# Fifteen raw weight blocks and two split slots in place of thirteen and three

## The chip, the cores and the metric

The kernel runs on the eight cores of one Trainium2 chip. Every core runs the same program on its own share of the tokens, and no data passes between the cores. The metric is the device time of one launch in microseconds, that of the slowest core.

## The reference

The model is a small two-layer trunk. Layer one is a gated matrix memory (mLSTM) followed by a feed-forward part with a width-3 convolution; layer two is stick-breaking attention followed by the same kind of feed-forward part. Cut to what matters for the stage around the change, the feed-forward part is:

```python
def conv_ffn(x, g_norm, w_up, w_conv, b_conv, w_down, prev):
    u = rmsnorm(x, g_norm) @ w_up
    a, val = u[..., :D_FF], u[..., D_FF:]
    ext = jnp.concatenate([prev.astype(a.dtype), a], axis=1)
    acc = b_conv
    for i in range(CONV_WIDTH):
        acc = acc + w_conv[i] * ext[:, i:i + T]
    h = jax.nn.gelu(acc.astype(jnp.float32)) * val.astype(jnp.float32)
    return h.astype(x.dtype) @ w_down, ...
```

`D_MODEL` is 1024 and `D_FF` is 2816, so there are 22 tiles of 128 hidden channels. Everything is float32. The mLSTM layer projects the normed input to q, k, v, an output gate and gates with one wide weight; k and v are computed for 512 tokens on every core, everything else for 128 tokens.

## The kernel before

**Weights.** All weights come from HBM in blocks of 128 partitions x 1024 float32 (512 KB), in the order in which TensorE (PE) uses them. `wraw` is a ring of `NRAW` such blocks. SyncE (SP) issues one transfer for each block, in order (`load_blocks`, L531); before it reuses a place in the ring it waits until block b - `NRAW` is done with. Of an ordinary block that is the end of its matmuls, of a split block the end of its split.

**Split blocks.** Most blocks are multiplied as plain float32 (L624). In two places the weights are the moving operand of 128 x 512 products, and there each block is split into a rounded high half and the rest, so that three passes (the block's high half and rest by the input's high half, its high half by the input's rest) stand for the one float32 product: the 12 blocks of the k and v weights at the start (L669 to L671, 24 matmuls for a block), and the 22 down-projection blocks of the second feed-forward part (L913 to L915, 6 matmuls for a block). 34 blocks are split in all. ScalarE (ACT) writes the high half into `whi` (L946), then VectorE (DVE) writes the rest into `wlo` (L1183). `whi` and `wlo` are a ring of `NSP` pairs of slots. ACT waits, before it writes the pair of split s, until PE has multiplied split s - `NSP`:

```python
if s >= NSP:
    multiplied(act, SPLIT_BLOCKS[s - NSP])
a(whi[:, s % NSP, :], wraw[:, c % NRAW, :], ACT.Copy).then_inc(w_high, 1)
```

These lines and their DVE twin are called at fixed places of the written-out order of each engine (`split_until`), and every engine takes its instructions in that order.

**The second feed-forward part** (from about 343 us to the end) runs over f = 0 to 21. PE's order (`tiles_b`) is, in step f: the up-projection block "a" of tile f, the block "v" of tile f, then the down block of tile f - 3 (`DOWN_LAG`); after step 21 the down blocks 19, 20 and 21 follow directly. Iteration f of ACT and of DVE runs over f = 0 to 22 and has this order:

- ACT: split f - 1 (high half), then the gelu of tile f (L972), then the high half of the hidden tile f - 1 (`hb`, L1149).
- DVE: split f - 1 (low half), then the convolution of tile f (L1220 to L1235), which reads PE's result "a", then the hidden tile f - 1 = v times gelu (L1244).
- GpSimd (POOL): the gelu of tile f times the norm's root (L1549), then the low half of the hidden tile f - 1 (L1610). PE's down block f - 1 waits for that low half and for the split f - 1.

In iteration 0 the first split stands at the place of split f - 1, and iteration 1 has none. PE results lie in eight banks of PSUM; two of them hold the output through this stage, the other six go round, three steps deep.

After the last down block the output is squared and summed, scaled and stored.

Of the kernel before, what the change touches and what calls it, by code (L numbers as in the profile page):

```python
# [43 lines left out]
NB = OFF_UPB + 3 * FT  # L44
DOWN_LAG = 3
DOWN_GROUPS = ((0, 8), (8, 8), (16, 6))
NRAW, NSP = 13, 3
BANKS = 8
STAT_LAG = 2
NSQ = 3  # L50
# [1751 lines left out]
```

## Time and profile before

| what | value |
| --- | --- |
| median of 3 runs | 466.04 us (464.91 to 466.13) |
| time of the profiled execution | 465.41 us |
| its span (slowest core, core 4) | 463.4 us |
| spans of the eight cores | 459.8 to 463.4 us |
| PE busy | 438.2 us, 95% of the span, 3209 matmuls |
| DVE, ACT, POOL busy | 186.0, 136.9, 57.6 us (40%, 30%, 12%) |
| data moved | 110.57 MB, mean 239 GB/s |
| chain that ended last, by engine | PE 91%, DVE 3%, DMA 2%, ACT 1%, SP's queue 1%, issue 1% |

The profile is one execution of the program, on the slowest core. A line of it names a line of the kernel, an engine, an operation and its output and inputs by the names of the program's tiles. The idle time in front of an instruction is put down to what ended last before it. The profiled execution is 0.63 us faster than the median of the runs.

### The profile page before, as it was taken

The numbers are of one execution on the slowest core, as the hardware profiler recorded it, in microseconds if no ns is written. First come the engines' busy times: TensorE is split into PE (matmuls) and PEld (weight loads), VectorE is DVE, ScalarE is ACT, GpSimd is POOL, SyncE is SP. The second block draws the span as 40 slices with busy tenths as digits, with TensorE's granted clock in tenths as the row PEclk, the third lists the DMA queues.
The fourth block names the chain that finished last, engine by engine and source line by source line (L and its number), as shares of the span: only waits on it lengthen the run. The fifth ranks groups of instructions, "written<-read, shape, count | busy, mean of one in ns | idle before, by whom it ended". The sixth has DMA issues, their size and how long they took to land.

```text
span 463.4 us, 7918 instructions; the slowest of 8 cores (459.8 to 463.4 us)
## 1 busy us (share of the span) xinstructions
PE 438.2 (95%) x3209; PEld 400.9 (87%) x3209; DVE 186.0 (40%) x492; ACT 136.9 (30%) x271; POOL 57.6 (12%) x104
## 2 busy tenths in 40 slices
PE   0989999999999999999999999999999999999990
PEld 0766888799989999999999999856999999999970
DVE  6674724105351545444400010133146664664642
ACT  3655440330423311111111150052353333333341
POOL 6580000000000211111100000000002112112120
PEclk9999999889999999999999999999999999999997
DMA  7999241124658999998899999958599999999501
GB/s 207 330 321 297 75 138 45 47 60 130 210 193 262 260 314 341 327 315 277 272 288 288 297 306 293 316 202 255 184 222 317 312 316 309 327 319 313 201 0 57
DMA packets 32573, 110.57 MB, mean 239 GB/s; under 512 B 3704, under 2 KB 4984, under 8 KB 32528
## 3 DMA queue, kind: packets, MB, share of 16 engines
q1 hardware_dynamic: 31280, 106.24, 72.4%
q0 software_dynamic: 1248, 3.74, 2.9%
q8 instruction: 27, 0.44, 0.4%
q14 instruction: 18, 0.15, 0.1%
HBM read 108.08 MB, written 1.88 MB: 237 GB/s over the span
## 4 chain that ended last, share of the span: by engine, by line
PE 91%; DVE 3%; DMA 2%; ACT 1%; SPq 1%; issue 1%; POOL 0%; DVEq 0%; ACTq 0%
PE banks L624 59%; PE banks L669 4%; PE banks L670 4%; PE banks L671 4%; PE banks L649 3%; DMA wraw<-in_wk 2%; PE banks L913 2%; PE banks L914 2%; PE banks L915 2%; PE banks L598 1%; PE banks L735 1%; DVE xhl L1252 1%; PE banks L712 1%; PE banks L826 1%; PE banks L857 1%; DVE wlo L1183 1%
## 5 line engine op out<-in xcount | busy, mean ns | idle before, releaser
L624 PE MATMUL banks<-xn,wraw 128*128 128x128 f32 x1024 | 115.5, 275 | 0.0
L624 PEld LDWEIGHTS banks<-xn,wraw 128*128 128x128 f32 x1024 | 115.1, 192 | 0.1
L624 PEld LDWEIGHTS banks<-xq,wraw 128*128 128x128 f32 x832 | 95.9, 192 | 1.5
L624 PE MATMUL banks<-xq,wraw 128*128 128x128 f32 x832 | 96.4, 275 | 0.0
L1183 DVE TENSOR_TENSOR wlo<-wraw,whi 128x1024 fp32r<-128x1024 f32 x34 | 42.7, 1256 | 52.6 <-ACT whi L946 52.5
L669 PE MATMUL banks<-whi,xhl 128*128 128x512 f32 x96 | 41.3, 431 | 11.8 <-DVE wlo L1183 11.8
L946 ACT ACTIVATE whi<-wraw 128x1024 fp32r<-128x1024 f32 x34 | 35.8, 1054 | 20.6 <-PE banks L671 7.4
L670 PE MATMUL banks<-wlo,xhl 128*128 128x512 f32 x96 | 40.4, 421 | 0.0
L624 PE MATMUL banks<-hf,wraw 128*128 128x128 f32 x352 | 40.3, 275 | 0.0
L671 PE MATMUL banks<-whi,xhl 128*128 128x512 f32 x96 | 40.2, 419 | 0.0
L624 PEld LDWEIGHTS banks<-hf,wraw 128*128 128x128 f32 x352 | 39.8, 192 | 0.0
L669 PEld LDWEIGHTS banks<-whi,xhl 128*128 128x128 f32 x96 | 19.5, 204 | 17.7 <-issue 11.2
L1193 DVE TENSOR_TENSOR x<-banks,x 128x128 f32<-128x128 f32 x24 | 6.9, 291 | 62.5 <-PE banks L624 62.5
L972 ACT ACTIVATE gel<-acc,par 128x128 f32<-128x128 f32 x22 | 8.8, 401 | 66.3 <-DVE acc L1235 66.3
L972 ACT ACTIVATE gelb<-accb,par 128x128 f32<-128x128 f32 x22 | 8.9, 403 | 60.5 <-DVE accb L1235 60.5
L671 PEld LDWEIGHTS banks<-whi,xhl 128*128 128x128 f32 x96 | 19.5, 204 | 4.9
L670 PEld LDWEIGHTS banks<-wlo,xhl 128*128 128x128 f32 x96 | 19.5, 203 | 4.8 <-issue 0.2
L1549 POOL TENSOR_TENSOR gelb<-gelb,rstd 128x128 f32<-128x128 f32 x22 | 10.1, 458 | 88.0 <-ACT gelb L972 88.0
L965 ACT ACTIVATE xn<-x,par 128x128 f32<-128x128 f32 x16 | 6.4, 400 | 49.2 <-DVE x L1193 49.2
L1220 DVE TENSOR_TENSOR ext<-banks,rstd 128x128 f32<-128x128 f32 x22 | 6.4, 291 | 35.6 <-PE banks L624 35.5
L913 PE MATMUL banks<-whi,hb 128*128 128x512 f32 x44 | 19.2, 436 | 0.8 <-POOL hb L1610 0.8
L1549 POOL TENSOR_TENSOR gel<-gel,rstd 128x128 f32<-128x128 f32 x22 | 10.1, 458 | 67.3 <-ACT gel L972 67.3
(216 smaller groups left out, 508.4 us busy)
## 6 DMA issues: line engine op xcount, KB each, us to landing
wraw<-in_up SPq DMA_DIRECT2D x88, 512.0 KB, 6.2
wraw<-in_down SPq DMA_DIRECT2D x38, 512.0 KB, 5.5
wraw<-in_wv SPq DMA_DIRECT2D x8, 512.0 KB, 16.3
wraw<-in_wo SPq DMA_DIRECT2D x8, 512.0 KB, 4.4
wraw<-in_wout SPq DMA_DIRECT2D x8, 512.0 KB, 4.4
wraw<-in_wka SPq DMA_DIRECT2D x8, 512.0 KB, 5.2
wraw<-in_wqb SPq DMA_DIRECT2D x8, 512.0 KB, 5.4
wraw<-in_wva SPq DMA_DIRECT2D x8, 512.0 KB, 5.4
```

Source lines behind the costliest of these rows:

```text
L624: ins = mm(out, wraw[:, b % NRAW, k * P:(k + 1) * P], src[:, k0 + k, :], start=(first and k == 0), stop=(last and k == n - 1))
L649: ins = mm(out, xn[:, k, :], wraw[:, at % NRAW, kk * 512:(kk + 1) * 512], start=(k == 0), stop=(k == KT - 1))
L669: mm(outs[t], xhl[:, k, 0, toks], hi, start=(k == 0), stop=False)
L670: mm(outs[t], xhl[:, k, 0, toks], lo, start=False, stop=False)
L671: ins = mm(outs[t], xhl[:, k, 1, toks], hi, start=False, stop=(k == KT - 1))
L913: mm(y[c], hb[:, f, 0, :], hi, start=False, stop=False)
L914: mm(y[c], hb[:, f, 0, :], lo, start=False, stop=False)
L915: ins = mm(y[c], hb[:, f, 1, :], hi, start=False, stop=last)
L946: a(whi[:, s % NSP, :], wraw[:, c % NRAW, :], ACT.Copy).then_inc(w_high, 1)
L972: a(gel_[:, f % 2, :], acc_[:, f % 2, :], ACT.Gelu_apprx_tanh, bias=par[:, gelu_bias + f:gelu_bias + f + 1]).then_inc(gelu_ready, 1)
L1183: v.tensor_tensor(wlo[:, s % NSP, :], wraw[:, c % NRAW, :], fb(whi[:, s % NSP, :]), ALU.subtract).then_inc(w_split, 1)
L1549: g.tensor_tensor(t, t, rstd[:, 0:W], ALU.mult).then_inc(root_ready, 1)
```

## The change

One line of constants is changed. The ring of raw blocks grows by two blocks (8 KB of each partition), the two rings of split slots lose one slot each (4 KB each), so the space taken is the same. Every use of the two constants follows: the places in the rings, SP's wait on block b - `NRAW`, and ACT's wait on split s - `NSP`. No instruction is added or taken away, and the order of each engine stays.

```diff
-NRAW, NSP = 13, 3
+NRAW, NSP = 15, 2
```

## Rows read from the trace of the kernel before

**Rows 1.** The waits of PE, the whole list: us in total, times, longest.
```profile
PE banks L669 <- DVE wlo L1183: 11.8, 2, 10.6
PE banks L826 <- DVE qb L1430: 1.1, 1, 1.1
PE banks L913 <- POOL hb L1610: 0.8, 1, 0.8
PE banks L624 <- DVE hx L1388: 0.8, 2, 0.4
```

**Rows 2.** The waits of ACT ahead of its split, two of that list.
```profile
ACT whi L946 <- PE banks L915: 6.4, 14, 0.5
...
ACT whi L946 <- DMA wraw<-in_down: 1.4, 2, 0.9
```

**Rows 3.** The timeline of iteration 20 (start us, us, engine line op, names).
```profile
437.79 1.06 ACT L946 ACTIVATE whi<-wraw 128x1024 fp32r<-128x1024 f32 x1 [0.46 <-PE banks L915]
...
442.00 0.29 ACT L1149 ACTIVATE hb<-hidb 128x128 fp32r<-128x128 f32 x1
...
442.59 0.45 POOL L1610 TENSOR_TENSOR hb<-hidb,hb 128x128 fp32r<-128x128 f32 x1
...
442.75 1.06 ACT L946 ACTIVATE whi<-wraw 128x1024 fp32r<-128x1024 f32 x1 [0.46 <-PE banks L915]
```

**Rows 4.** The timeline of ACT, two splits running of which the second waits for nothing.
```profile
423.32 1.06 ACT L946 ACTIVATE whi<-wraw 128x1024 fp32r<-128x1024 f32 x1 [0.89 <-DMA wraw<-in_down]
...
427.85 1.06 ACT L946 ACTIVATE whi<-wraw 128x1024 fp32r<-128x1024 f32 x1
```

**Rows 5.** The timeline of the last four down blocks, 18 to 21.
```profile
447.23 0.39 PE L915 MATMUL banks<-whi,hb 128*128 128x512 f32 x1
...
447.72 1.06 ACT L946 ACTIVATE whi<-wraw 128x1024 fp32r<-128x1024 f32 x1 [0.46 <-PE banks L915]
...
450.03 0.40 PE L915 MATMUL banks<-whi,hb 128*128 128x512 f32 x1
...
450.66 0.45 POOL L1610 TENSOR_TENSOR hb<-hidb,hb 128x128 fp32r<-128x128 f32 x1 [2.65 <-ACT hb L1149]
...
451.26 0.47 PE L913 MATMUL banks<-whi,hb 128*128 128x512 f32 x1 [0.83 <-POOL hb L1610]
...
452.50 0.40 PE L915 MATMUL banks<-whi,hb 128*128 128x512 f32 x1
```

**Rows 6.** The timeline of the k and v stage: ACT, DVE, and one row of PE.
```profile
50.29 1.06 ACT L946 ACTIVATE whi<-wraw 128x1024 fp32r<-128x1024 f32 x1 [0.67 <-PE banks L671]
...
61.53 1.06 ACT L946 ACTIVATE whi<-wraw 128x1024 fp32r<-128x1024 f32 x1 [2.70 <-PE banks L671]
...
62.62 1.23 DVE L1183 TENSOR_TENSOR wlo<-wraw,whi 128x1024 fp32r<-128x1024 f32 x1 [2.53 <-ACT whi L946]
...
64.99 2.79 ACT L1032 ACTIVATE vaug<-banks,rcol 128x512 f32<-128x512 f32 x4 [2.40 <-PE banks L671]
...
72.52 0.60 PE L698 MATMUL banks<-ident,ktok 128*128 128x128 f32 x4
```

**Rows 7.** The windows view: us, PE, PEld, DVE, ACT, POOL busy, PEclk, DMA share, GB/s.
```profile
362.00:442.00 80.00, 80.00 (x612) 75.64 (x611) 45.89 (x131) 26.88 (x49) 13.93 (x32) 1.00 0.91 293
82.00:84.50 2.50, 2.50 (x7) 1.93 (x7) 1.22 (x2) 1.68 (x6) 0.00 (x0) 0.50 0.06 10
449.50:452.90 3.40, 2.56 (x10) 1.45 (x9) 0.74 (x2) 2.26 (x4) 0.99 (x2) 1.00 0.07 18
453.00:456.00 3.00, 0.00 (x0) 0.00 (x0) 2.23 (x7) 1.09 (x4) 0.00 (x0) 1.00 0.01 3
457.00:460.00 3.00, 0.00 (x0) 0.00 (x0) 0.00 (x0) 0.00 (x0) 0.00 (x0) 0.50 0.51 180
```

**Rows 8.** The timeline of PE in the k and v stage, two neighbours.
```profile
83.43 0.63 PE L671 MATMUL banks<-whi,xhl 128*128 128x512 f32 x1
83.86 0.63 PE L669 MATMUL banks<-whi,xhl 128*128 128x512 f32 x1
```

## The prediction

> **What bounds the kernel now.** I read the table of engines first: PE is busy in 95% of the span, and nine tenths of the chain that ended last are PE's. So only what makes PE wait, or lengthens what stands before its first or behind its last matmul, moves the time. Next the list of PE's waits [rows 1]: the reader is to see that it has four lines and that none of them ends on a transfer. Almost all of the first line is one wait of 10.6 us at the start; the others are 0.8 to 1.1 us. So two more raw blocks have nothing to take away on PE. Third, the waits of ACT [rows 2]: ahead of the down splits it waits 14 times for a down block's last pass (L915), at most 0.5 us. The split slots hold ACT back already with three pairs, in nearly every step.
>
> Then one step by the timeline [rows 3]. Split 19 starts at 437.79 and split 20 at 442.75, so a step is 4.96 us, and ACT's wait of 0.46 us in front of each says that PE sets it. From the start of an iteration's split to the end of its `hb` high half are 442.00 + 0.29 - 437.79 = 4.50 us, to the end of POOL's low half 442.59 + 0.45 - 437.79 = 5.25 us. An iteration is one chain through ACT and DVE: split high, split low, convolution, gelu, hidden, `hb`. Where ACT waits for nothing, the next split starts 427.85 - 423.32 = 4.53 us after the last one [rows 4]. So an iteration takes 4.53 us and PE gives it 4.96.
>
> **The change part by part: the down splits.** ACT writes split f - 1 at the head of iteration f. With three pairs it waits for down block f - 4, which PE finishes in step f - 1; with two it waits for down block f - 3, which PE finishes at the end of step f, behind a and v of that tile. Behind the waiting split stand the gelu and `hb` of ACT, and, through DVE's low half, the convolution and the hidden tile, so whole iterations run one step later against PE.
>
> In the middle of the stage that costs PE nothing. An iteration that starts at a step's end delivers its low half 5.25 us later, and PE starts 0.15 us after that (450.66 + 0.45 = 451.11 to 451.26 [rows 5]). The down block that needs it starts 2 x 4.96 us after the step's end less its own 1.63 us (451.26 to 452.50 + 0.40 [rows 5]), so at 8.29. The cover is 8.29 - 5.40 = 2.89 us in every step. The value is 0; if that cover went, each us over it would come back in some 19 steps.
>
> At the end there are no more a and v blocks to hide behind. Before: down 18 ends at 447.23 + 0.39 = 447.62, split 21, the last, starts at 447.72, and down block 21 at 451.26, 3.54 us later [rows 5]. After: at 447.72 only split 20 can start, because its slot was that of split 18. Its iteration, with the convolution and gelu of tile 21, takes 4.53 us, so split 21 starts at 452.25 and down block 21 at 452.25 + 3.54 = 455.79. The steps between are earlier: `hb` low 19 comes at 442.75 + 5.25 = 448.00, so down 19 runs from 448.15 to 449.78, and frees the slot for split 21; `hb` low 20 comes at 447.72 + 5.25 = 452.97, and down 20 runs from 453.12 to 454.75. So the loss is one iteration, 4.53 us. Its bounds: 4.50, up to where `hb` ends, and 4.96, a whole step. I take 4.53, which is measured on the same chain without a wait.
>
> **The matmuls after the holes.** PE then stands still from 449.78 to 453.12, 3.3 us, and again for 1.0 us. The trace of before has no hole of 3.3 us with matmuls behind it. Through the wait of 0.83 us the granted clock read 1.00; after the last matmul, which ended at 452.90, it read 1.00 to 456 and 0.50 (1.2 GHz) from 457 [rows 7]. At 0.50 the starts of this shape are 83.86 - 83.43 = 0.43 us apart [rows 7, 8], at 1.00 they are (452.50 - 451.26) / 5 = 0.25 [rows 5]. Six matmuls of the last block at the lower level would cost 6 x 0.18 = 1.1 us; a slow down 20 would end at 453.12 + 6 x 0.43 = 455.7, still ahead of block 21. The hole of 3.3 us lies between the 0.83 us that left the clock alone and the 4.1 us (457.0 less 452.9) by whose end it had fallen, so the bounds are 0 and 1.1, and I take the middle, 0.55. The Trainium skill, "TensorE: Matmul & The Clock Gate", section "HAM oscillation", has it that a wait between bursts of matmuls puts the clock back and the next burst starts cold; by that the term would be the whole 1.1 and the sum 0.55 higher. The trace agrees for the end of the program, with 0.50 from 457, and has no case between bursts of this length.
>
> **The k and v splits.** Here too each split waits for one block more. Two splits that waited for PE, with one between them, start 61.53 - 50.29 = 11.24 us apart, so a block takes 5.62 us. With two pairs split s may start when block s - 2 ends, and PE needs it one block later. A split takes 62.62 + 1.23 - 61.53 = 2.32 us [rows 6]: 3.3 us are left. Behind the waiting split on ACT stand the gate's exponentials and the copies of v, on DVE the gate's steps. The closest of them is the first v copy: now at 64.99, it follows a split that moves from 61.53 to 67.15, so it ends at 67.15 + 1.06 + 2.79 = 71.0, and PE next needs those banks at 72.52 [rows 6]. The cover is 1.5 us; the value 0, up to 1 us if it is thinner.
>
> **The raw ring.** SP's loads run two blocks further ahead. ACT's two waits for `in_down`, 1.4 us in all [rows 2], should go. They lie in iterations with cover, so 0 on the time. A split block's place is given free up to a step later, but asked for two blocks later; PE waits for no load now. DMA is busy 0.91 in this stage [rows 7], and the same bytes flow. Bounds: a gain of 1.4, a loss of 0; I take 0.
>
> **The sum.** 4.53 + 0.55 = 5.1. The profiled execution took 465.41 us for a span of 463.4, so 2.0 us lie around it; it becomes 470.5. It was 0.63 below the median of the runs, 466.04, from which I forecast 471.1 us. The likeliest case alone spans 466.04 + 4.50 - 0.6 = 469.9 to 466.04 + 4.96 + 1.1 + 0.6 = 472.7, with 0.6 for where the runs fall.
>
> **Rivals.**
> - *Two pairs are enough: no change, 466.0 us, chance 0.04.* Split 20 holds its slot from 442.75 to the end of its down block at 450.43, 7.7 us [rows 3, 5]; two slots give 2 x 4.96 = 9.9. By that count nothing waits. The Trainium skill, "Trainium Kernel Development and Optimization", section "Best Practices", asks for double buffers to overlap transfer and compute, which would make the third pair superfluous. Against it: the count is good for the middle of the stage only; where the three down blocks follow each other the wait for the slot has no cover.
> - *The loads decide: faster, 464.6 us, chance 0.03.* If ACT's late loads do set back the last iterations, a ring of 15 wins the 1.4 us of [rows 2]. It decides only if the split's wait for its slot does not come later than the load, and ACT's 14 waits for L915 say that it does.
> - *The stage stalls throughout: slower, 475 to 485 us, chance 0.06.* If POOL or DVE, now beside other PE work, deliver `hb` more than 2.89 us later than now, each step adds the excess; 0.5 to 1 us in 19 steps is 9.5 to 19 us. For it: the chain leaves only 0.43 us of a step. Against it: that chain works on PE's schedule today, merely earlier by a step.
> - *The loss stays in the iteration but is half hidden, 468 to 469.5 us, chance 0.07*: DVE's convolution of tile 21 gets done ahead, so that only the split's own 2.3 us and the hidden tile stand in the end. The code's order speaks against it: the low half of split 20 stands in front of that convolution.
>
> The forecast has 0.80. **How the numbers follow:** below 469.2 I leave the two cases on the other side and most of the half-hidden one, above 473.2 the stalls. What can be told from no change is 0.3%, 1.4 us. Slower by more than that: 0.80 + 0.06 + 0.07 = 0.93; within: 0.04; faster: 0.03.
>
> **What would show it.** PE's waits for POOL's `hb` (L913) grow from one of 0.8 us to three of about 0.5, 3.3 and 1.0. ACT's split 2 of the stage waits for the first down block, and then each split waits for L915. Split 21 starts 4.5 us later after down 18 than now. PE's busy time and its waits in the k and v stage stay. The clock near the end shows 0.50 before the last matmul, or not. It would be wrong if PE waited inside the steps, if the first stage grew, or if the last iteration started before down 18 ended.

## The result

The changed kernel takes 470.29 us (median of 4 runs, 470.0 to 470.87). The kernel before, measured again beside it, takes 465.48 us. The ratio is 1.0109, with a 95% interval of 1.0096 to 1.0123: slower by 4.8 us. The forecast was 471.1 us, in a range of 469.2 to 473.2. In the experiments below the times are medians of all runs, the ratios come from the runs with an undisturbed clock alone, and the first four runs stood on a chip whose clock read 0.81 in long stretches, where the kernel before takes 504.6 us.

PE's waits after, the whole list (us in total, times, longest), to be read against [rows 1]:

```profile
PE banks L669 <- DVE wlo L1183: 12.6, 2, 11.9
PE banks L913 <- POOL hb L1610: 3.9, 2, 3.3
PE banks L826 <- DVE qb L1430: 1.1, 1, 1.1
PE banks L624 <- DVE hx L1388: 0.8, 2, 0.4
```

One line has grown: PE's down blocks wait for POOL's low half of the hidden tile, 3.9 us where it was 0.8. The first line is mostly the wait for the first weights at the start, which differs from core to core (PE's first matmul starts at 10.6 to 11.6 us before, at 10.0 to 11.9 after), and no line is new. ACT's waits ahead of its splits, against [rows 2]:

```profile
ACT whi L946 <- PE banks L671: 22.1, 7, 5.6
...
ACT whi L946 <- PE banks L915: 11.9, 19, 3.8
```

Before, the list had this line for the k and v stage:

```profile
ACT whi L946 <- PE banks L671: 7.4, 3, 4.0
```

ACT waits for a slot in 26 of its 34 splits now, where it was 17, in the k and v stage (L671) 22.1 us where it was 7.4, and its waits for `in_down` are gone from the list. All of this is idle time of ACT, and idle time of an engine off the chain costs nothing by itself. Where it reaches PE is seen in the timeline of the last four down blocks on the slowest core (core 1), against [rows 5]:

```profile
446.39 0.40 PE L915 MATMUL banks<-whi,hb 128*128 128x512 f32 x1
...
446.88 1.06 ACT L946 ACTIVATE whi<-wraw 128x1024 fp32r<-128x1024 f32 x1 [0.46 <-PE banks L915]
447.32 0.48 PE L913 MATMUL banks<-whi,hb 128*128 128x512 f32 x1 [0.53 <-POOL hb L1610]
...
450.79 0.40 ACT L972 ACTIVATE gelb<-accb,par 128x128 f32<-128x128 f32 x1 [2.85 <-DVE accb L1235]
451.10 0.29 ACT L1149 ACTIVATE hb<-hidb 128x128 fp32r<-128x128 f32 x1
...
451.30 1.04 ACT L946 ACTIVATE whi<-wraw 128x1024 fp32r<-128x1024 f32 x1
451.68 0.46 POOL L1610 TENSOR_TENSOR hb<-hidb,hb 128x128 fp32r<-128x128 f32 x1
452.28 0.76 PE L913 MATMUL banks<-whi,hb 128*128 128x512 f32 x1 [3.33 <-POOL hb L1610]
...
454.22 0.46 POOL L1610 TENSOR_TENSOR hb<-hidb,hb 128x128 fp32r<-128x128 f32 x1 [2.08 <-ACT hb L1149]
...
454.98 0.63 PE L913 MATMUL banks<-whi,hb 128*128 128x512 f32 x1
455.40 0.63 PE L914 MATMUL banks<-wlo,hb 128*128 128x512 f32 x1
...
457.11 0.63 PE L915 MATMUL banks<-whi,hb 128*128 128x512 f32 x1
```

Down block 18 ends at 446.39 + 0.40 = 446.79. The split at 446.88 is that of block 20; before, it was that of block 21. The gelu, `hb` and the split of block 21 follow it at 450.79 to 451.30. PE stands still for 3.33 us, and then its matmuls start 0.43 us apart instead of 0.25. The windows of that core show the clock:

```profile
446.00:449.00 3.00, 2.42 (x10) 1.35 (x8) 1.03 (x1) 1.48 (x3) 0.87 (x2) 1.00 0.00 0
449.00:451.00 2.00, 0.00 (x0) 0.00 (x0) 1.79 (x8) 0.21 (x1) 0.00 (x0) 1.00 0.00 0
453.00:457.00 4.00, 4.00 (x11) 2.99 (x10) 0.80 (x2) 2.10 (x4) 1.00 (x2) 0.50 0.06 15
```

The last column but two is the granted clock: 1.00 (2.4 GHz) up to the hole and into it, 0.50 (1.2 GHz) in the work behind it, on this core to the last matmul. On three cores it came back sooner, as on core 3, whose down block 21 starts at 453.55:

```profile
452.00:453.00 1.00, 1.00 (x4) 0.81 (x3) 0.36 (x2) 0.59 (x2) 0.22 (x1) 0.50 0.00 0
...
454.00:455.00 1.00, 1.00 (x6) 0.71 (x4) 0.00 (x0) 0.38 (x2) 0.00 (x0) 1.00 0.17 45
```

All eight cores can be compared by four lengths, worked out from the PE rows of each core: the **gap** from the end of down block 18 to the start of down block 21, **block 20** and the **last block**, each from its first to its last matmul's start, and the **tail** from the end of down block 18 to the end of down block 21.

| kernel | gap, us | block 20, us | last block, us | tail, us |
| --- | --- | --- | --- | --- |
| before | 3.63 to 3.64 | 1.16 to 1.17 | 1.24 to 1.25 | 5.26 to 5.28 |
| after | 8.18 to 8.19 | 2.27 to 2.28 | 1.33 to 2.14 | 9.92 to 10.96 |

The rest of the program has not moved. The median over the cores of the time from PE's first down block (step 3 of the last stage) to its last matmul grew from 96.68 to 102.00 us, while the medians of the earlier stretches behind the k blocks are the same to 0.01 us: 34.05 us for gates and v blocks up to `own_keys` (L698), 57.5 us from there to the transposes (L772), 168.1 us from these to the scores (L826), 42.64 us on to the output's first matmul (L905), 14.21 us from that to the first down block.

### The profile page after: what moved, and what is told of

It is laid out like the page before. It is cut to its first block, busy times and chain, and to the rows that moved or that the text cites. A ratio compares the mean times of both kernels' runs of the same rounds, so it can differ in the third digit from the quotient of the medians.

```text
span 468.3 us, 7919 instructions; the slowest of 8 cores (463.0 to 468.3 us)
## 1 busy us (share of the span) xinstructions
PE 439.2 (94%) x3209; PEld 401.3 (86%) x3209; DVE 186.0 (40%) x492; ACT 137.3 (29%) x271; POOL 57.5 (12%) x104
## 4 chain that ended last, share of the span: by engine, by line
PE 90%; DVE 4%; DMA 2%; ACT 1%; SPq 1%; issue 0%; POOL 0%; DVEq 0%; ACTq 0%
PE banks L624 59%; PE banks L669 4%; PE banks L670 4%; PE banks L671 4%; PE banks L649 3%; DMA wraw<-in_wk 2%; PE banks L913 2%; PE banks L914 2%; PE banks L915 2%; PE banks L598 1%; PE banks L735 1%; DVE xhl L1252 1%; DVE wlo L1183 1%; PE banks L712 1%; PE banks L826 1%; PE banks L857 1%
## 5 line engine op out<-in xcount | busy, mean ns | idle before, releaser
L669 PE MATMUL banks<-whi,xhl 128*128 128x512 f32 x96 | 40.8, 425 | 12.6 <-DVE wlo L1183 12.6
L946 ACT ACTIVATE whi<-wraw 128x1024 fp32r<-128x1024 f32 x34 | 36.0, 1058 | 40.4 <-PE banks L671 22.1
L671 PE MATMUL banks<-whi,xhl 128*128 128x512 f32 x96 | 39.5, 411 | 0.0
L913 PE MATMUL banks<-whi,hb 128*128 128x512 f32 x44 | 20.2, 460 | 3.9 <-POOL hb L1610 3.9
L671 PEld LDWEIGHTS banks<-whi,xhl 128*128 128x128 f32 x96 | 19.2, 200 | 4.8
```

The costliest lines, as they stand in the source:

```text
L669: mm(outs[t], xhl[:, k, 0, toks], hi, start=(k == 0), stop=False)
L671: ins = mm(outs[t], xhl[:, k, 1, toks], hi, start=False, stop=(k == KT - 1))
L913: mm(y[c], hb[:, f, 0, :], hi, start=False, stop=False)
```

## The experiments

The kernel before ran beside each, and where two times stand against each other the second is its. The diffs are shortened to the lines that matter. Two of the first four runs were repeated on another chip. A gap is that of the eight cores of the profiled execution.

**Only the slots.** Two pairs, the raw ring left at 13.

```diff
-NRAW, NSP = 13, 3
+NRAW, NSP = 13, 2
```

> Raw ring left at 13 blocks, split slots cut from three pairs to two. Theory T (the whole loss is the last iteration held behind a split that waits for its slot, plus a lower clock in the matmuls after the hole): same as the change, 470.3 us, and 8.2 us from the end of down block 18 to the start of down block 21, against 3.6 before. Rival R (the raw ring has a share): if two more blocks cost something, 13 blocks give 466 to 469.5 us; if they won something, 471 us or more.

On the first chip the run took 509.8 against 504.6 us, with a gap of 8.02 to 8.19 us. It was repeated:

> The run with two pairs and 13 raw blocks once more, since the first stood on a chip whose clock read 0.81 for long stretches. Theory T: loss against the kernel before as in the change, ratio 1.009 to 1.012, down 21 8.0 to 8.2 us after the end of down 18. Rival R: the raw ring has a share, ratio under 1.008 or over 1.013.

The repeat took 470.57 against 465.76 us, a ratio of 1.0103 (1.0081 to 1.0125), with a gap of 8.08 to 8.19 us. That is the change's own loss, without its two raw blocks. Their part cannot be told from zero.

**Only the last two splits.** Three pairs and 13 raw blocks; in ACT's split, splits 32 and 33 of the program (20 and 21 of the stage) wait as with two pairs.

```diff
-multiplied(act, SPLIT_BLOCKS[s - NSP])
+multiplied(act, SPLIT_BLOCKS[s - (2 if s in (32, 33) else NSP)])
```

> The kernel before (13 raw blocks, three pairs), but splits 20 and 21 of the last stage wait for down blocks 18 and 19, as they would with two pairs; all other waits as before. Theory T: these two waits are the whole of the loss: 470.0 to 470.6 us, down 21 8.2 us after the end of down 18. Rival S (the loss is spread over the k and v stage or the steps): 466 to 468 us.

On the first chip the run took 508.8 against 504.6 us, with a gap of 8.18 to 8.20 us. It was repeated:

> The run in which only splits 20 and 21 wait as with two pairs, once more for the same reason. Theory T: ratio 1.009 to 1.012, as the change. Rival S: under 1.006.

The repeat took 470.48 against 465.76 us, a ratio of 1.0093 (1.0072 to 1.0115), with a gap of 8.03 to 8.20 us. These two waits of 34 splits bring the whole loss, as far as the intervals tell. PE's list has the same line as after. It is a little longer, since down 19 does not wait here and PE comes to the hole sooner:

```profile
PE banks L913 <- POOL hb L1610: 4.2, 2, 4.1
```

**The split behind the iteration's other work.** The change, with ACT's order gelu, `hb`, split and DVE's order convolution, hidden tile, split. In iteration 21 DVE leaves the split out, so that the low half of split 20 comes behind hidden tile 21.

```diff
 # ACT, iteration f
-split_until(s0 + max(f, 1))
 if f < FT: gelus(...)
 if f: a(hb[:, g, 0, :], hidb[:, g % 2, :], ACT.Copy)
+split_until(s0 + max(f, 1))
 # DVE, iteration f
-split_until(splits_from + max(f, 1))
 ...
+if f != FT - 1: split_until(splits_from + max(f, 1))
```

> The change, but in the second feed-forward part ACT and DVE put the split at the end of an iteration, behind the convolution, gelu and hidden tile (and DVE's low half of split 20 behind hidden tile 21). Two slots as in the change. Theory T: what hurts is the work queued behind the waiting split, not the slot; down block 21 starts about 3.9 us after the end of down 18 (8.2 in the change), no hole over 1.5 us, 465.5 to 466.3 us. Rival S (two slots cost time all through the stage): no better than 469.5 us.

The run took 504.93 against 504.55 us, a ratio of 0.9991 (0.9956 to 1.0025): the loss is gone with two pairs in place. The gap is 3.97 to 4.17 us, 0.3 to 0.5 more than before, which the time does not resolve. The hole has shrunk to about a microsecond, with another releaser (core 0):

```profile
481.56 0.50 PE L913 MATMUL banks<-whi,hb 128*128 128x512 f32 x1 [1.06 <-DVE wlo L1183]
...
483.07 0.40 PE L913 MATMUL banks<-whi,hb 128*128 128x512 f32 x1
```

So here the missing slot costs almost only through what is queued behind the waiting split.

**The hole filled.** The change, with matmuls on PE between down blocks 19 and 20, into a drained bank.

```diff
+if f == FT - 2:
+    copied(pe, USE[r, "a", f])
+    for _ in range(26):
+        mm(bank(USE[r, "a", f])[:, 0:W], mean_d[:, :], ident[:, :], start=True, stop=True)
 ready(b)
```

> The change, with 26 matmuls of 128 x 128 put on PE between down blocks 19 and 20, into a bank that nobody reads any more; they take 26 x 0.112 = 2.9 us of the 3.3 us in which PE stood still. Theory C (the clock has a share of the loss): down 21 still starts 8.2 us after the end of down 18, but down 20 and 21 run at the full level on every core (1.24 us from first to last start, against 1.33 to 2.14), the clock reads 1.00 until after the last matmul, and the time falls by 0.5 to 0.9 us to 469.4 to 469.8. Rival: the hole alone is the loss, 470.3 us.

The run took 509.3 against 504.6 us, a ratio of 1.0078 (1.0049 to 1.0107). The size of the filling was a mistake: a float32 matmul of this shape stands as two instructions of 0.112 us in the trace and takes 0.22 us, so 26 of them overran the hole and the gap grew to 8.45 to 9.53 us. With 13 in place of 26:

> As the run with the filled hole, but with 13 matmuls between down blocks 19 and 20, since one of them takes 0.22 us and 26 overfilled the hole: 2.9 us of the 3.3. Theory C: down 20 starts when it does in the change, 5.5 us after the end of down 18, and down 21 8.0 to 8.2 after it, both at the full level on every core (1.24 us from first to last start); the tail from the end of down 18 to the end of down 21 is 9.8 us on all cores, against 9.9 to 10.96 in the change, and the loss against the kernel before falls from 4.8 to 4.0 to 4.5 us. Rival: the clock costs nothing that the time shows, loss 4.8 us.

This run took 469.35 against 465.13 us, a ratio of 1.0087 (1.0057 to 1.0118). Here are, for the slowest core, the timeline of PE, in which 13 matmuls stand as 26 instructions, and a window of the last two blocks (line numbers are shifted by four):

```profile
448.46 3.06 PE L911 MATMUL banks<-ident,mean_d 128*128 128x128 f32 x26
451.96 0.47 PE L917 MATMUL banks<-whi,hb 128*128 128x512 f32 x1 [0.43 <-POOL hb L1614]
...
454.49 0.47 PE L917 MATMUL banks<-whi,hb 128*128 128x512 f32 x1 [0.90 <-POOL hb L1614]
```

```profile
452.00:457.00 5.00, 3.23 (x12) 2.02 (x12) 2.19 (x4) 2.33 (x6) 0.99 (x2) 1.00 0.05 12
```

The gap is 8.02 to 8.03 us and each of the last two blocks 1.24 to 1.25 on all eight cores, the tail 9.66 to 9.68 against 9.92 to 10.96. So the low clock cost the cores of the changed kernel 0.3 to 1.3 us. The intervals of the two ratios, 1.0087 and 1.0109, overlap, so the times alone would not show it; the rows do.

**One pair.** 15 raw blocks, `NSP` = 1.

> 15 raw blocks and one pair of split blocks. Theory T, with the cover worked out for the change (2.89 us a step with two pairs, so 2.1 us short with one): PE waits in every step of the last stage, 2.1 to 2.4 us each, some 40 us, more at the end (three down blocks of about 7 us each), and 2.3 us or more for each of 11 blocks of the k and v stage: 70 to 105 us slower than before in all. Rival (a pair has spare time beyond the count, as two pairs do): under 40 us slower.

The run took 575.92 against 465.13 us: 110.8 us slower, a little over the range.

```profile
PE banks L624 <- DVE hidb L1244: 42.9, 18, 2.6
PE banks L669 <- DVE wlo L1183: 26.4, 9, 11.3
PE banks L913 <- POOL hb L1610: 14.6, 3, 5.5
```

The 18 waits of 2.4 us in the steps have the size that the count of the cover gave, 2.1 to 2.4. But PE waits there for DVE's hidden tile, that is for the bank of an earlier v, and not for POOL's low half: of the two covers the bank's is the thinner. Set against the profile before, PE's idle time grew by 77.6 us, which lies inside the range. Its busy time grew by 32.9 us, from 438.2 to 471.1, with a mean granted clock of 0.93 where it was 0.99, and that the range had not counted.

**The trade the other way, and its two halves.** 11 raw blocks and four pairs.

> The trade the other way: 11 raw blocks and four pairs of split blocks. Theory T: no wait for a slot is left; iterations then run as early as the convolution's input allows, about 0.5 us earlier, so down 21 starts about 3.1 us after the end of down 18 and the time falls by 0 to 0.6 us. ACT waits longer for the down loads, which costs nothing in the middle of the stage. Rival R (the loads decide, two blocks are needed ahead): PE waits for transfers and the kernel is 2 us or more slower than before.

The run took 467.65 against 465.13 us, a ratio of 1.0048 (1.0030 to 1.0066): slower, where the theory had no change or a small gain. Is it the fourth pair or the ring? 11 raw blocks and three pairs:

> 11 raw blocks, three pairs. It tells why 11 raw blocks with four pairs were slower. Theory D (the down loads come too late with 11 blocks, ACT falls behind and has not caught up at the end): ACT waits for in_down 10 times or more, down 21 starts 4 to 6 us after the end of down 18, ratio 1.003 to 1.007. Rival F (the fourth pair of slots is what hurts): as the kernel before, 3.64 us, ratio 1.000.

This run took 467.94 against 465.76 us, a ratio of 1.0043 (1.0028 to 1.0059), with a gap of 4.19 to 7.50 us (4.06 to 6.04 with four pairs). It is the ring; what a fourth pair does beside 13 raw blocks was not run. The list of the slowest core has both ends of the chain, the transfer at ACT and POOL's `hb` at PE:

```profile
ACT whi L946 <- DMA wraw<-in_down: 12.7, 10, 3.1
...
PE banks L913 <- POOL hb L1610: 3.3, 2, 2.7
```

A late load holds ACT back, and an iteration started late has the same end as one held for a slot:

```profile
434.01 1.06 ACT L946 ACTIVATE whi<-wraw 128x1024 fp32r<-128x1024 f32 x1 [3.14 <-DMA wraw<-in_down]
...
438.42 1.04 ACT L946 ACTIVATE whi<-wraw 128x1024 fp32r<-128x1024 f32 x1
...
442.81 1.04 ACT L946 ACTIVATE whi<-wraw 128x1024 fp32r<-128x1024 f32 x1
...
447.21 1.04 ACT L946 ACTIVATE whi<-wraw 128x1024 fp32r<-128x1024 f32 x1
...
451.61 1.04 ACT L946 ACTIVATE whi<-wraw 128x1024 fp32r<-128x1024 f32 x1
```

After a wait of 3.14 us ACT's next four splits wait neither for a load nor for a slot. Its iterations take 4.39 to 4.41 us each, against PE's 4.96. That wins back some 0.56 us a step, but the program ends before ACT has caught up.

**Looking for a faster kernel.** Three pairs, 13 raw blocks, the split last in every iteration of ACT and DVE.

> The kernel before (13 raw blocks, three pairs) with the split put behind the convolution, gelu and hidden tile in each iteration of ACT and DVE. Theory T: the wait of 0.83 us before the last down block goes, since hidden tile 21 no longer stands behind the last split; down 21 starts 2.6 to 2.7 us after the end of down 18 (3.64 before); 1.0 us faster than before, ratio 0.998. Rival: the order moves the work of ACT and DVE against PE in the steps, and PE waits there: 1 us or more slower.

The run took 465.45 against 465.13 us, a ratio of 1.0011 (0.9992 to 1.0029); the gap is 4.12 to 4.16 us, where 2.6 to 2.7 was expected. The wait for POOL has gone and one for the split stands in its place:

```profile
448.91 0.31 ACT L1148 ACTIVATE hb<-hidb 128x128 fp32r<-128x128 f32 x1 [1.49 <-DVE hidb L1242]
449.13 1.05 ACT L946 ACTIVATE whi<-wraw 128x1024 fp32r<-128x1024 f32 x1
...
450.21 1.22 DVE L1183 TENSOR_TENSOR wlo<-wraw,whi 128x1024 fp32r<-128x1024 f32 x1 [1.33 <-ACT whi L946]
...
451.49 0.51 PE L913 MATMUL banks<-whi,hb 128*128 128x512 f32 x1 [1.08 <-DVE wlo L1183]
```

The last split now starts behind `hb`, and it is the longer piece. With the split last, two pairs had a gap of 3.97 to 4.17 us, DVE's iteration 21 being a little different: in that order a third pair buys nothing at the end. So only the last iteration was changed, and only on DVE:

```diff
 # DVE
-split_until(splits_from + max(f, 1))
+if f < FT: split_until(splits_from + max(f, 1))
 ...  # hidden tile f - 1
+split_until(splits_from + FT)      # behind the loop
```

> The kernel before, but in the last iteration alone DVE computes hidden tile 21 ahead of the low half of split 21; ACT's order stays. Theory T: the last hb no longer stands behind the last split, PE's wait of 0.83 us goes and down 21 starts 2.64 us after the end of down 18 on every core (3.64 before): 1.0 us, ratio 0.998, about what can be measured. Rival: another wait takes its place, as it did when the order was changed in every iteration, and the 3.64 us stay.

The run took 465.63 against 465.76 us, a ratio of 0.9988 (0.9966 to 1.0010). PE's list has no line for L913 any more, the gap is 2.87 to 2.88 us and the tail 4.51 to 4.53 on all eight cores, against 3.64 and 5.28. These 0.76 us are in the rows; the time does not resolve them.

## Why the prediction was right

- **The loss is one iteration at the end.** The step put the start of down block 21 at 455.79, which is 8.17 us after the end of block 18. Measured: 8.18 to 8.19 on every core. The run with only two waits changed has that gap on six of eight cores (8.03 to 8.04 on the other two) and a ratio that cannot be told from the change's, and the run with the split behind the other work removes the loss with the slots still two. This cause is shown.
- **Its size was a little too large, and an error of the other sign hid it.** The iteration was put at 4.53 us. After, split 21 follows split 20 by 451.30 - 446.88 = 4.42 us, and with the hole filled the gap is 8.03. The missing 0.16 us came from a slow down block 20, which ended later than the data of block 21 came; the prediction had it end just ahead of them. That also made the third of the three waits foretold vanish: the data of block 21 are there at 454.22 + 0.46 = 454.68, and PE gets to its first matmul at 454.98. With the hole filled the third wait is there, 0.90 us.
- **The clock: the near hit is partly luck.** The bounds were 0 and 1.1 us, the value 0.55. Against the filled hole, three cores lost 0.3 to 0.4 us of tail and five lost 1.3, so no core had the middle, and five went over the upper bound, in which a slow block 20 cost nothing. The Trainium skill, "TensorE: Matmul & The Clock Gate", section "HAM oscillation", has it that the burst behind a wait that is long enough starts cold. The trace agrees on all eight cores, whose block 20 is slow (2.27 to 2.28 us); on three of them the last block is mostly fast again (1.33 to 1.48). The prediction also says that the trace of before has no hole of 3.3 us with matmuls behind it. It overlooks the wait for the first weights (core 4, PE):

```profile
10.60 0.76 PE L669 MATMUL banks<-whi,xhl 128*128 128x512 f32 x1 [10.60 <-DVE wlo L1183]
11.16 0.63 PE L670 MATMUL banks<-wlo,xhl 128*128 128x512 f32 x1
11.59 0.63 PE L671 MATMUL banks<-whi,xhl 128*128 128x512 f32 x1
...
16.69 0.39 PE L671 MATMUL banks<-whi,xhl 128*128 128x512 f32 x1
16.92 0.39 PE L669 MATMUL banks<-whi,xhl 128*128 128x512 f32 x1
```

  Behind it the starts are 0.43 us apart, as at the lower level, and after 16.69 they are 0.23 apart; the windows view reads 1.00 there all the same, so it is the starts that tell. On the eight cores 7 to 14 matmuls in a row are followed so late. Down blocks 20 and 21 have 12 between them, so by this row, an estimate from the nearest case, block 20 and a part or all of block 21 would be slow, and that is what came.
- **The sum.** 4.39 us of iteration and 0.3 to 1.3 of clock are 4.7 to 5.7 us of tail by core. The median core's span grew by 5.4 us, from 461.2 to 466.6, the slowest one's by 4.9, from 463.4 to 468.3. Foretold were 5.1, and the time grew by 4.8. The slowest core is another one than before (core 1 for core 4): its down block 18 ends at 446.79 where it was 447.62, so 0.83 us of its longer tail do not show in the time.
- **The middle of the stage cost nothing.** ACT's split 2 of the stage waits for the first down block, as foretold, and PE has no wait inside the steps:

```profile
357.48 1.06 ACT L946 ACTIVATE whi<-wraw 128x1024 fp32r<-128x1024 f32 x1 [3.77 <-PE banks L915]
...
362.44 1.06 ACT L946 ACTIVATE whi<-wraw 128x1024 fp32r<-128x1024 f32 x1 [0.45 <-PE banks L915]
```

  The cover of 2.89 us was the wrong one, though: the run with one pair shows that PE would first wait for a bank. There it was short by 2.4 us a step and not 2.1, so with two pairs an estimated 4.96 - 2.4 = 2.6 us are left.
- **The k and v stage cost nothing.** Against [rows 6], the split that waits starts at 67.84 and the first v copies end at 68.80 + 2.41 = 71.2; PE reads on at 73.21 in this execution. 2.0 us were left where 1.5 were foretold.

```profile
67.84 1.06 ACT L946 ACTIVATE whi<-wraw 128x1024 fp32r<-128x1024 f32 x1 [4.56 <-PE banks L671]
68.80 2.41 ACT L1032 ACTIVATE vaug<-banks,rcol 128x512 f32<-128x512 f32 x4
...
73.21 0.60 PE L698 MATMUL banks<-ident,ktok 128*128 128x128 f32 x4
```

- **The raw ring was worth nothing**, in the direction of the change. The reason given, that no wait of PE ends on a transfer, was too weak: at 11 blocks none does either, and the kernel loses 2 us through late loads.

## What to carry to other kernels

The depth of a ring has to be judged at the end of its stage as well as in the steps. With two pairs the shallower ring only moved the producer later against the consumer in the steps, because the cover lasted; with one pair it did not last, and every step paid. Where the consumer's other work ran out, the shift came due once, in full. So look at what is queued in order behind the waiting producer and whether that could go first. And a list of waits names the last releaser only: a late transfer can reach PE under another engine's name, so follow the chain back before calling a transfer free.

## What was not expected of the hardware

A hole of 3.3 us put the matmuls behind it at the lower level on all eight cores, from the first matmul of block 20 on, but the clock came back at different times: on three cores within the last block (starts over 1.33 to 1.48 us), on five not before its end (2.13 to 2.14). 13 matmuls in the hole, whose results nobody reads, kept the reading at 1.00 on the slowest core and the last block at 1.24 to 1.25 us on all eight.

The low reading of [rows 7] from 82 to 84.5 us stands behind no hole at all. PE had been busy without a pause, from 79.32 on with sixteen small matmuls; why the clock fell there was not tested:

```profile
79.32 2.05 PE L712 MATMUL banks<-gneg,pick 8*128 8x128 f32 x16
```
